# Own-token matmuls of a four-branch mixer layer move 128 columns instead of 86

### Which function is being tuned?

```python
p = split_columns((h @ lp['w_in'] + lp['b_in']).astype(jnp.float32))
...
branches = jnp.stack([ya, yb, yc, yd], axis=0)
proj = jnp.einsum('nbtw,nwd->nbtd', branches, lp['w_branch'])
gates = jax.nn.sigmoid(p['gates'].reshape(bsz, t, N_BRANCH, D_MODEL))
merged = jnp.einsum('btnd,nbtd->btd', gates, proj)
out = merged @ lp['w_out']
...
q = (xb @ w_q).astype(jnp.float32).reshape(-1, PEER_HEADS, 2, PEER_DK // 2)
...
act = jax.nn.gelu(jnp.einsum('nd,nhkd->nhk', xb, u[idx]).astype(jnp.float32)) * g
return jnp.einsum('nhk,nhkd->nd', act, v[idx])
```

### What was edited?

The moving operand of these four groups of matmuls becomes 128 columns wide, and each result has 128 columns in its bank. In `hT` the last 42 are the next tokens; in `ybr`, `mrg_all` and `h2P` they are zeros, written by three memsets on GpSimd. Whoever reads a bank takes the first 86 columns of each 128. The number of matmuls, of weight loads and of bytes moved by DMA stays. The matmuls that are not in the diff keep their 86 columns.

```diff
-        ybr = fx.take(NBR * HO).rearrange("p (n h t) -> p n h t", n=NBR, h=HEADS)
+        ybr_all = fx.take(NBR * HEADS * P)
+        ybr = ybr_all.rearrange("p (n h t) -> p n h t", n=NBR, h=HEADS)
...
+        def own_part(ap):
+            return ap.rearrange("p (c t) -> p c t", t=P)[:, :, 0:OWN]
...
-                        o = bank(key)[:, (2 * i + j) * OWN:(2 * i + j + 1) * OWN]
+                        o = bank(key)[:, (2 * i + j) * P:(2 * i + j + 1) * P]
                         for k in range(KD):
-                            mm = mm_(o, slab(s + i)[:, k, j * P:(j + 1) * P], hT[:, k, 0:OWN], start=(k == 0), stop=(k == KD - 1))
+                            mm = mm_(o, slab(s + i)[:, k, j * P:(j + 1) * P], hT[:, k, 0:P], start=(k == 0), stop=(k == KD - 1))
...
-                    o = bank(('proj', n, i))[:, c * OWN:(c + 1) * OWN]
+                    o = bank(('proj', n, i))[:, c * P:(c + 1) * P]
...
+            pe.wait_ge(S("pads"), 2)
             pe.wait_ge(S("ld_small"), 32)
...
-                    o = bank(('out', j))[:, jj * OWN:(jj + 1) * OWN]
+                    o = bank(('out', j))[:, jj * P:(jj + 1) * P]
...
+                            if k == 0:
+                                pe.wait_ge(S("pads"), 3)
                             pe.wait_ge(S("h2T"), k + 1)
-                        mm = mm_(o, slab(s)[:, k, g * P:(g + 1) * P], h2T[:, k, :], start=(k == 0), stop=(k == KD - 1))
+                        mm = mm_(o, slab(s)[:, k, g * P:(g + 1) * P], h2P[:, k, :], start=(k == 0), stop=(k == KD - 1))
...
-                TT(g, g, t, ALU.mult).then_inc(S("branches"), 1)
+                TT(g, g, heads(t), ALU.mult).then_inc(S("branches"), 1)
...
+            pt.memset(ybr_all, 0.0).then_inc(S("pads"), 1)
+            pt.memset(mrg_all, 0.0).then_inc(S("pads"), 1)
             pool.wait_ge(S("ld_x"), 32)
...
             pool.wait_ge(S("branches"), NBR)
+            pt.memset(h2P[:, :, OWN:P], 0.0).then_inc(S("pads"), 1)
```

More of the change, by code:

```diff
@@ L237, in build_kernel @@
         mrg_all = fx.take(D)
-        mrg = mrg_all[:, 0:2 * HO]
-        mrgT = mrg.rearrange("p (k t) -> p k t", k=KD)
+        mrgT = mrg_all.rearrange("p (k t) -> p k t", k=KD)
         lr_keep = mrg_all[0:16].rearrange("p (d t) -> p d t", d=2)
-        xs2 = fx.take(2 * HO).rearrange("p (k t) -> p k t", k=KD)
+        assert fx.at <= 2 * GR * D
         fx.at = 2 * GR * D
@@ L376, in build_kernel @@
         km.at = ra0 + 2048
-        xt = km.take(D, OWN)
+        xt_all = km.take(D)
+        xt, xs2 = xt_all[0:OWN], xt_all[:, 0:2 * HO].rearrange("p (k t) -> p k t", k=KD)
         actz, weigh = (km.take(NZ * OWN).rearrange("p (r c) -> p r c", r=NZ) for _ in range(2))
@@ L384, in build_kernel @@
         h2 = h2x[0][0:OWN]
-        h2T = km.take(KD * OWN).rearrange("p (k t) -> p k t", k=KD)
+        h2P = km.take(KD * P).rearrange("p (k t) -> p k t", k=KD)
+        h2T = h2P[:, :, 0:OWN]
         r_sk = km.take(16 * P).rearrange("p (g e) -> p g e", g=16)
@@ L901, in queries @@
                 for g in range(g0, g1):
-                    o = bank(key)[:, (2 * j + g) * OWN:(2 * j + g + 1) * OWN]
+                    o = bank(key)[:, (2 * j + g) * P:(2 * j + g + 1) * P]
                     for k in range(KD):
                         if i == 0 and g == 0:
+                            if k == 0:
+                                pe.wait_ge(S("pads"), 3)
                             pe.wait_ge(S("h2T"), k + 1)
-                        mm = mm_(o, slab(s)[:, k, g * P:(g + 1) * P], h2T[:, k, :], start=(k == 0), stop=(k == KD - 1))
+                        mm = mm_(o, slab(s)[:, k, g * P:(g + 1) * P], h2P[:, k, :], start=(k == 0), stop=(k == KD - 1))
                 if g1 == 2 and i + 1 == STEPS[c][1]:
@@ L1059, in gated @@
                 for c in range(4):
-                    ins = A(ybr[:, n, c, :], bank(key)[:, c * OWN:(c + 1) * OWN], func, bias=V(name, c))
+                    ins = A(ybr[:, n, c, 0:OWN], bank(key)[:, c * P:c * P + OWN], func, bias=V(name, c))
                 ins.then_inc(free_sem(key), 1)
@@ L1069, in gate @@
                 for c in range(4):
-                    ins = A(g_sig[:, i * HO + c * OWN:i * HO + (c + 1) * OWN], bank(key)[:, c * OWN:(c + 1) * OWN], ACT.Sigmoid,
+                    ins = A(g_sig[:, i * HO + c * OWN:i * HO + (c + 1) * OWN], bank(key)[:, c * P:c * P + OWN], ACT.Sigmoid,
                             bias=V('gates', 8 * n + 4 * i + c))
@@ L1264, in query_copy @@
                 g0, n = 2 * STEPS[c][0], 2 * (STEPS[c][1] - STEPS[c][0])
-                A(qT[g0 // 8][:, g0 % 8:g0 % 8 + n, :].rearrange("p g t -> p (g t)"), bank(('w_q', c))[:, 0:n * OWN], ACT.Copy)\
+                A(qT[g0 // 8][:, g0 % 8:g0 % 8 + n, :], own_part(bank(('w_q', c))[:, 0:n * P]), ACT.Copy)\
                     .then_inc(free_sem(('w_q', c)), 1)
@@ L1466, in _ @@
             got('a_q')
-            TT(heads(a_q), heads(bank('a_q')[:, 0:HO]), bias4('a_q'), ALU.add).then_inc(free_sem('a_q'), 1)
+            TT(heads(a_q), own_part(bank('a_q')), bias4('a_q'), ALU.add).then_inc(free_sem('a_q'), 1)
             ready(dve, ['a_q'])
@@ L1544, in query @@
                 got(key)
-                link(TT(q[:, :, 0:OWN], heads(bank(key)[0:dk, 0:HO]), bias4(name, dk), ALU.add))
+                b = heads(bank(key)[0:dk, 0:HO]) if name == 'c_q' else own_part(bank(key))
+                link(TT(q[:, :, 0:OWN], b, bias4(name, dk), ALU.add))
                 TSC(m['q'], m['q'], dk ** -0.5, None, ALU.mult).then_inc(free_sem(key), 1)
@@ L1574, in head_norm @@
                 link(STT(out=t, in0=r, scalar=P ** 0.5, in1=o, op0=ALU.mult, op1=ALU.mult))
-                g = gate.rearrange("p h t -> p (h t)")
-                TT(g, g, t, ALU.mult).then_inc(S("branches"), 1)
+                g = gate[:, :, 0:OWN]
+                TT(g, g, heads(t), ALU.mult).then_inc(S("branches"), 1)
             dve.wait_ge(S("a_ha"), 1)
@@ L1584, in proj @@
                     key = ('proj', n, i)
-                    o, g = mrg[:, i * HO:(i + 1) * HO], g_sig[:, i * HO:(i + 1) * HO]
+                    o, g = mrgT[:, 4 * i:4 * i + 4, 0:OWN], heads(g_sig[:, i * HO:(i + 1) * HO])
                     ready(dve, [('gate', n, i)])
@@ L1589, in proj @@
                         dve.wait_ge(S("lr_moved"), 1)
-                        TT(o, bank(key)[:, 0:HO], g, ALU.mult).then_inc(free_sem(key), 1)
+                        TT(o, own_part(bank(key)), g, ALU.mult).then_inc(free_sem(key), 1)
                         ready(dve, [key])
@@ L1594, in proj @@
                         dve.wait_ge(S("merged"), 2 * n + i)
-                        TT(g, bank(key)[:, 0:HO], g, ALU.mult).then_inc(S("weighted"), 1)
+                        TT(g, own_part(bank(key)), g, ALU.mult).then_inc(S("weighted"), 1)
                         dve.wait_ge(S("weighted"), 2 * n - 1 + i)
@@ L1783, in _ @@
             ready(dve, ['d_g'])
-            y3 = ybr[:, 3].rearrange("p h t -> p (h t)")
-            TT(y3, y3, d_hs, ALU.mult).then_inc(S("branches"), 1)
+            y3 = ybr[:, 3, :, 0:OWN]
+            TT(y3, y3, heads(d_hs), ALU.mult).then_inc(S("branches"), 1)
             proj(2)
@@ L1800, in _ @@
                     c = 2 * j + jj
-                    ins = STT(out=xT[:, c, :], in0=bank(('out', j))[:, jj * OWN:(jj + 1) * OWN], scalar=modv[:, 16 + c:17 + c],
+                    ins = STT(out=xT[:, c, :], in0=bank(('out', j))[:, jj * P:jj * P + OWN], scalar=modv[:, 16 + c:17 + c],
                               in1=xT[:, c, :], op0=ALU.mult, op1=ALU.add)
```

### Where does the old version spend its time?

One profiled execution on the slowest core, in us unless ns is written; L12 is line 12 of the kernel. 1 busy time (PEld: TensorE's weight loads), 2 busy tenths in 40 slices (PEclk: granted clock), 3 DMA queues, 4 the chain that ended last, 5 costly groups with the idle time before them and its releaser, 6 DMA issues.

```text
span 984.6 us, 10106 instructions; the slowest of 8 cores (944.7 to 984.6 us)
## 1 busy us (share of the span) xinstructions
PE 832.5 (85%) x3794; PEld 631.6 (64%) x3794; DVE 445.7 (45%) x948; ACT 262.2 (27%) x562; POOL 229.7 (23%) x230
## 2 busy tenths in 40 slices
PE   0489885999999999999888999999889768766675
PEld 0158774888999788876778998998854214221111
DVE  0944656523030332317546522104686875333444
ACT  1260100026101300224377201102042332233233
POOL 1440010403800221203125400000233522333330
PEclk9789998889755889899895565556768998999998
DMA  8889996040423321404423332543869999999994
GB/s 283 280 222 316 306 321 224 1 147 25 171 86 129 128 77 59 171 1 139 171 83 118 129 128 66 203 181 132 286 213 335 320 340 335 341 339 333 351 423 200
DMA packets 29473, 199.72 MB, mean 203 GB/s; under 512 B 3820, under 2 KB 4076, under 8 KB 6512
## 3 DMA queue, kind: packets, MB, share of 16 engines
q0 software_dynamic: 16816, 114.44, 34.2%
q1 hardware_dynamic: 11664, 83.56, 24.1%
q10 hardware_dynamic: 944, 1.08, 0.3%
HBM read 197.29 MB, written 1.01 MB: 201 GB/s over the span
## 4 chain that ended last, share of the span: by engine, by line
PE 61%; DMA 24%; DVE 7%; issue 4%; ACT 3%; SPq 0%; POOL 0%; DVEq 0%; POOLq 0%; ACTq 0%
DMA mem<-uv_in,mem 17%; PE ps L494 17%; PE ps L507 13%; PE ps L546 4%; PE ps L981 3%; DMA mem<-slabs_in 3%; PE ps L832 3%; PE ps L866 3%; PE ps L906 2%; DVE mem L1371 2%; PE ps L777 2%; DMA mem<-pos_in 2%; PE ps L749 2%; DMA mem<-bf_in 2%; PE ps L796 1%
## 5 line engine op out<-in xcount | busy, mean ns | idle before, releaser
L981 PE MATMUL ps<-mem 128*86 128x512 f32 x344 | 170.2, 628 | 65.2 <-ACT mem L1313 65.2
L494 PE MATMUL ps<-mem 128*128 128x256 f32 x768 | 179.6, 396 | 8.7 <-DMA mem<-slabs_in 5.4
L494 PEld LDWEIGHTS ps<-mem 128*128 128x128 f32 x768 | 151.6, 199 | 32.3 <-DMA mem<-slabs_in 5.9
L981 PEld LDWEIGHTS ps<-mem 128*86 128x86 f32 x344 | 49.5, 160 | 181.4 <-ACT mem L1313 117.9
L1824 DVE SCALAR_TENSOR_TENSOR mem<-mem 128x1024 f32<-128x1024 f32 x86 | 105.4, 1227 | 96.9 <-DMA mem<-uv_in,mem 87.7
L507 PE MATMUL ps<-mem 128*128 128x86 f32 x896 | 148.6, 347 | 0.0
L507 PEld LDWEIGHTS ps<-mem 128*128 128x128 f32 x896 | 146.2, 260 | 1.9 <-issue 1.4
L2156 POOL DMA_INDIRECT mem<-uv_in,mem x86 | 89.7, 1043 | 179.2 <-DVE mem L1824 81.5
L1371 DVE SCALAR_TENSOR_TENSOR mem<-mem 128x1024 f32<-128x1024 f32 x48 | 59.8, 1287 | 43.9 <-DMA mem<-mods_in 43.6
L1310 ACT ACTIVATE mem<-mem 128x1 f32<-128x1 f32 x86 | 17.4, 202 | 161.6 <-DVE mem L1824 161.5
L546 PE MATMUL ps<-mem 128*128 128x86 f32 x256 | 47.4, 376 | 0.0
(11 more groups left out here) (384 smaller groups left out, 998.2 us busy)
## 6 DMA issues: line engine op xcount, KB each, us to landing
mem<-slabs_in SPq DMA_DIRECT2D x68, 1024.0 KB, 6.6
mem<-mods_in POOLq DMA_DIRECT2D x16, 1024.0 KB, 15.4
mem<-bf_in SPq DMA_DIRECT2D x4, 1024.0 KB, 14.9
mem<-x_in SPq DMA_DIRECT2D x1, 2048.0 KB, 15.2
mem<-pos_in SPq DMA_DIRECT2D x1, 2048.0 KB, 20.4
mem<-uv_in,mem POOLq DMA_INDIRECT x86, 18.6
mem<-cst_in SPq DMA_DIRECT2D x1, 1323.0 KB, 22.6
mem<-lruw_in POOLq DMA_DIRECT2D x1, 1024.0 KB, 5.2
```

Source lines behind the costliest of these rows:

```text
L494: mm = mm_(bank(key)[:, i * 256:(i + 1) * 256], hT[:, k, n * P:(n + 1) * P], slab(s + i)[:, k, :], start=(k == 0), stop=(k == KD - 1))
L981: mm = mm_(ps[0:OWN, a, :], actz[:, i % NZ, :], v_ring[:, RING_AT[i % GR], a * 512:(a + 1) * 512], start=(i == 0), stop=(i == OWN - 1))
```

### How fast was the old version?

| | |
|---|---|
| median of 3 runs (lowest, highest) | 1009.92 us (998.8, 1025.84) |
| the profiled execution: time, span of its slowest core | 986.35 us, 984.6 us |
| spans of the 8 cores | 944.7 to 984.6 us |
| mean granted TensorE clock, slowest core | 0.827 |
| PE, PEld, DVE, ACT, POOL busy | 85%, 64%, 45%, 27%, 23% of the span |

### What happened to the run time?

Run time went down by 8.2%.

| | before | after |
|---|---|---|
| median (lowest, highest), 4 runs each | 1004.36 us (996.11, 1025.84) | 915.24 us (911.82, 919.13) |
| the profiled execution: time, slowest span | 986.35 us, 984.6 us | 919.13 us, 917.3 us |
| spans of the 8 cores | 944.7 to 984.6 us | 889.9 to 917.3 us |
| mean granted clock, by core | 0.827 to 0.869 | 0.904 to 0.927 |

The ratio is 0.9177, 95% interval 0.9104 to 0.925: 8.2% less time. In some executions the cores of one die run at a lower clock than the others, whatever the kernel; ratios and intervals leave those out, medians and ranges don't, so the ratio rests on 998.8 and 996.11 us of before (mean 997.5) and on all four executions of after (mean 915.4).

What follows compares the result with a forecast made beforehand. It took PE's chain, each 86-column matmul costing its weight load at a lowered clock, as the bound in the touched stages. Savings of 86 us less 14 for slab waits leave 72 off 1009.92: 938 us, range 905 to 978.

Steps and rivals of the forecast that it cites:

- The 42 extra columns cost nothing at equal clock: In the touched stages each matmul costs its weight load: 114 ns with 86 columns, 115 ns with 128, at full clock.
- The wide form holds the clock: From 600 to 700 us, where the clock was 0.56 of full, 128-column matmuls were expected to hold 2.4 GHz.
- The unchanged narrow matmuls and the gaps pull the clock down anyway: Strongest counter-case: clock doesn't hold, added waits and strided reads bring 1013 us; chances 0.09 within 2%, 0.03 slower.
- First branch: 257 to 347 us: 128 matmuls from 27.46 to about 14.5 us, others in proportion some 18 more; saves 31 us.
- Later levels of the third branch: 521 to 587 us: seven groups of 32 matmuls save some 2.4 of 3.3 us each, PE then waiting; 17 us.
- The projections: 128 projection matmuls go from 27.31 to 14.5 us, saving 13 us.
- Last gate, `w_out` and `w_q`: The last gate and the `w_out` and `w_q` matmuls together save about 25 us.
- The deduction of 14 us for slab waits: Taken off the 86 us: 1 MB slabs every 3.8 us would need 276 GB/s where 168 flow, so waits appear.
- The gathers only start earlier: After 720 us the gathers are bound by DMA and only start earlier; no saving or loss of their own.
- Memsets and strided reads under 2 us: The added memsets and strided reads of results cost under 2 us.

### Why was the prediction right, and where its sizes were off?

The forecast was 938 us with a range of 905 to 978, 7.1% under the 1009.92 us known then. The measured time is 915.24 us against 1004.36: 8.9% less by the medians, 8.2% by the ratio.

**The main cause, shown.** The change gives no work back; moving 128 columns instead of 86 keeps TensorE's granted clock at 2.4 GHz in dense stretches where it had fallen to 1.2 GHz. The stretch from 250 to 300 us went from 0.59 to 0.96 of full clock, and a run of 128 weight loads with their matmuls from 27.46 to 14.54 us. With the whole change in place but 86 columns moved again, the kernel took the time of before (ratio 0.9999, interval 0.992 to 1.0078). So the gain comes from the columns; layout, reads and waits have at most the 0.8% of that interval.

**"The 42 extra columns cost nothing at equal clock": right.** At full clock, 32 matmuls take 3.80 us with 86 columns and 3.84 us with 128. What is paid for is the load of the 128x128 weights: before the change the loads were busy for all 40.00 us from 270 to 310 us. The Trainium skill, "TensorE: Matmul & The Clock Gate", section "LDWEIGHTS (loading the stationary operand)", has the load's time depend on its columns, which gives an estimate of 107 ns for 128 of them. The trace comes near it at full clock with 114 ns a matmul, and not at half clock, where it is 222 ns (7.12 us for 32); the measurement decides.

**"The wide form holds the clock": right in dense stretches.** The evidence before was one sequence: narrow matmuls at half clock, 48 wide ones, narrow ones at full clock. It was small but of the right kind, as it compared the same instruction on both sides. The Trainium skill, "TensorE: Matmul & The Clock Gate", section "What's actually happening", says that the default is 1.2 GHz and that activity releases it to 2.4. The traces agree with both levels. The same page, in "Why this matters for your kernels", tells to avoid idle gaps between bursts of matmuls, lest the clock fall back. Here that is not enough: before the change PE was busy 50.00 of 50 us at a clock of 0.59. What the matmuls move counts too. In the stage of projections and `w_out` the clock rose from 0.56 to 0.91 and not to 1.0, as waits now stand between the matmuls.

**"The unchanged narrow matmuls and the gaps pull the clock down anyway": the rival fell, but for a rest.** After the change the 64 alternating matmuls of 86 columns in the first branch's last part take 7.1 us in place of 13.7, without being touched; after a wide run, so short a narrow one stays at full clock. A long narrow run does lose the clock: with only queries and gates wide, the 96 first matmuls of `w_out` took 20.69 us on the slowest core. And gaps still cost a little: behind a wait of 4.70 us 32 wide matmuls took 5.94 us instead of 3.84, behind one of 4.80 us 16 took 3.75 instead of 1.95.

**The sum, term by term, in the traced executions.** First branch: 31 us forecast, 31.7 measured. Later levels of the third branch: 17 forecast, with PE waiting for VectorE and GpSimd part of the time, and 16.9 measured. The projections: 13 forecast, 9.0 measured (27.3 to 18.3 us), as 3.5 us of slab waits came up inside them. Last gate, `w_out` and `w_q`: 25 forecast, 23.8 measured, waits included. The deduction of 14 us for slab waits was the term mis-sized: PE waits for slabs 9.0 us in this stage after the change and 1.8 us before, so 7 us more. The slabs did come late, but seldom. In all, these stages gave back 81.4 us where 72 were forecast.

**A term that was missing.** "The gathers only start earlier" was not quite so. The stage of the gathers went from 257.2 to 266.7 us on the slowest cores, and from 260.0 to 264.2 us in the mean of all eight. From 740 to 880 us, where all eight cores gather in both traces, the slowest core gets the same rate, before and after:

```profile
740.00:880.00 140.00, 108.54 (x294) 42.55 (x292) 85.07 (x233) 43.83 (x140) 50.56 (x48) 0.95 0.99 334
```

```profile
740.00:880.00 140.00, 99.36 (x252) 36.05 (x252) 55.83 (x102) 39.14 (x137) 44.01 (x45) 0.96 0.99 335
```

The difference lies at the end. Before and after, by slices of 24.6 and 22.9 us:

```profile
GB/s 283 280 222 316 306 321 224 1 147 25 171 86 129 128 77 59 171 1 139 171 83 118 129 128 66 203 181 132 286 213 335 320 340 335 341 339 333 351 423 200
```

```profile
GB/s 279 315 217 276 341 310 328 31 93 93 5 268 153 163 109 1 184 1 150 115 76 121 179 184 98 338 216 280 283 324 328 339 334 343 336 334 344 331 326 168
```

Before the change the cores reached this stage spread over 44 us (683.0 to 727.4), and three were done at 944.7 to 947.9 us, in the slice in which the slowest moved 423 GB/s. After it they reached it within 24 us (627.0 to 650.6), and no slice of the gathers is above 344. So before, the last core may have had bandwidth that the finished ones left: the rows fit this, but it was not tried. Beside it the gathers vary by themselves: with 86 columns in the new layout they took 260.6 us on the slowest core, but 265.8 us in the mean of all eight.

In the pair of traces this loss of 9.5 us, with 4.5 us in two stages that the sum leaves out, and the 9.4 us by which the saving was forecast too small work against each other: 67.3 us measured, 72 forecast. That the two are so near is luck in part.

**Where the saving was mis-sized: 89 us by the medians, 82 by the ratio, 67 by the traces.** The forecast took the saving read off one trace, 72 us, from a median of 1009.92 us that other executions had given. The executions that the ratio counts went from 997.5 to 915.4 us in the mean. So of the 23 us between 938 and 915.24, some 12 are the starting point and some 10 the saving. The traced execution of before was 11 us quicker than that mean, at 986.35 us, and the traced one of after 4 us slower, at 919.13: that makes 67 of 82. Which stages made the other executions of before slower isn't known, as only traced ones have rows. What the traces show is that the change brings the cores together: before, `w_out` took 27.7 us on five cores (half clock) and 14.6 to 14.9 us on three, after it 14.7 to 15.0 us on all eight, and the spans of the cores went from 40 us apart to 27. As the slowest core counts, it was one with the 27.7 us before.

**"Memsets and strided reads under 2 us": not contradicted.** The two memsets at the start take 1.82 and 0.97 us on GpSimd, which then waits 17.47 us for a DMA, and the third takes 0.39 us. The kernel with 86 columns moved in the new layout took the time of before, but an interval of some 8 us to either side can't tell 2 us from nothing.

### What carries over to other kernels?

Where a matmul's cost is that of its weight load, look at the granted clock beside it: if the same instruction costs twice as much in one stretch as in another while PE is busy throughout, moving more columns can pay although they compute nothing. Stay at widths where the move costs no more than the load: at full clock 86 and 128 columns cost 114 ns here, 256 columns 217 ns. Real neighbours and zeros both worked; in this kernel 10 extra columns brought 75 of the 85 us that 42 brought, by medians, so try a few widths.

When a metric is the slowest of many cores, price a change on several executions, and not on one trace: here the saving was 67 us between two traces and 82 us between the means of two and of four executions. And look at all cores: a change that brings them closer together may cost the last one bandwidth that it had to itself, which the rows fit here and no run tried.

### What did the runs show of the hardware?

- TensorE's granted clock falls to 0.5 (1.2 GHz) under back-to-back matmuls of 86 columns without any idle time: the first 64 in 7.27 us, the next 64, behind 16 matmuls of one column, in 13.79 us. Before the change it is 0.50 from 270 to 310 us with PE busy 40.00 of 40 us. It doesn't fall at once, nor every time: 128 such matmuls took 14.5 us at full clock at 468 us of the trace before, and the 128 of `w_out` 14.6 to 14.9 us on three of its eight cores.
- In the same place, with 96, 107 and 128 columns, 128 matmuls took 14.51, 14.52 and 14.54 us, and with 86 they took 27.5. The answer in time was not graded with the columns.
- The clock that was lost came back during 48 matmuls of 128 columns (6.91 us, against 5.46 us where it was high all along). With only projections, `w_out` and `w_q` wide, the first 64 projections took 8.08 us behind narrow matmuls at half clock, the next 64 7.41.
- One trace after the change showed a clock of 0.88 to 0.91 on all eight cores from 62 to 90 us, ahead of the first widened matmul, with 31.13 us on the slowest core for 128 matmuls of 256 columns in place of 27.79. The seven other traces, one of them of the same kernel, showed 1.00 and 27.79. No run here explains it.
- While all eight cores gather, the slowest gets 334 and 335 GB/s, before and after the change; with three cores done it moved 423 GB/s in one slice.
